# Recurrent gates as packed 64-row weight tiles, with staged spills and an earlier first gate eviction

**Profiler page.** How to read it: one execution, slowest core, us unless ns; L and a number is a source line. 1 busy time by engine, 2 the same in 40 slices (tenths; PEclk the granted TensorE clock), 3 DMA queues, 4 the chain that set the end, 5 groups by cost and what they waited for, 6 DMA issues and landing times.

```text
span 3209.8 us, 39658 instructions
## 1 busy us (share of the span) xinstructions
PE 3128.2 (97%) x15270; PEld 2489.6 (78%) x15270; DVE 1357.5 (42%) x1391; ACT 791.8 (25%) x1119; POOL 1048.5 (33%) x879
## 2 busy tenths in 40 slices
PE   8999999998999999999999999999999999999998
PEld 6776677895888888888767777886578888888886
DVE  7988864334431111113556556123665311111124
ACT  3005772014220101102343534113542201011011
POOL 3333323230333333333323333333353333333350
PEclk9999999999999999999999999999999999999999
DMA  3110012130111111111312121423031111111121
GB/s 137 46 41 31 2 49 70 46 111 1 46 49 50 46 53 46 46 52 46 111 50 79 62 72 53 166 68 138 27 119 51 47 46 51 49 47 53 46 66 53
DMA packets 50084, 194.33 MB, mean 61 GB/s; under 512 B 5680, under 2 KB 6320, under 8 KB 48560
## 3 DMA queue, kind: packets, MB, share of 16 engines
q1 hardware_dynamic: 43776, 152.50, 14.9%
q10 hardware_dynamic: 6192, 40.14, 3.3%
HBM read 171.12 MB, written 21.50 MB: 60 GB/s over the span
## 4 chain that ended last, share of the span: by engine, by line
PE 87%; DVE 8%; ACT 2%; issue 1%; DMA 1%; POOL 1%; SPq 0%; ACTq 0%; DVEq 0%; POOLq 0%
PE psum L443 70%; PE psum L834 3%; DVE cacc L1311 2%; PE psum L705 2%; PE psum L540 2%; PE psum L526 2%; PE psum L555 2%; PE psum L433 1%; PE psum L754 1%; PE psum L767 1%; PE psum L656 1%; DMA raw<-weights 1%; PE psum L781 1%; PE psum L636 1%; DVE P L1681 0%
## 5 line engine op out<-in xcount | busy, mean ns | idle before, releaser
L443 PE MATMUL psum<-A_hi,w_hi 128*128 128x512 f32 x2176 | 680.4, 394 | 18.4 <-DVE A_lo L1288 13.4
L443 PE MATMUL psum<-A_lo,w_hi 128*128 128x512 f32 x2176 | 671.4, 390 | 0.0
L443 PE MATMUL psum<-A_hi,w_lo 128*128 128x512 f32 x2176 | 671.0, 390 | 0.0
L359 POOL TENSOR_TENSOR small<-ident 128x1 f32<-128x1 f32 x250 | 62.7, 251 | 1831.6 <-PE psum L443 1783.7
L365 POOL TENSOR_TENSOR w_lo<-raw,w_hi 128x1024 fp32r<-128x1024 f32 x234 | 590.3, 2523 | 19.6
L443 PEld LDWEIGHTS psum<-A_hi,w_hi 128*128 128x128 f32 x2176 | 408.4, 188 | 113.4 <-issue 27.4
L443 PEld LDWEIGHTS psum<-A_lo,w_hi 128*128 128x128 f32 x2176 | 409.4, 188 | 85.5
L443 PEld LDWEIGHTS psum<-A_hi,w_lo 128*128 128x128 f32 x2176 | 409.1, 188 | 85.6
L443 PE MATMUL psum<-B_hi,w_hi 128*128 128x512 f32 x1472 | 455.1, 390 | 3.1 <-POOL w_lo L365 2.0
L443 PE MATMUL psum<-B_hi,w_lo 128*128 128x512 f32 x1472 | 453.2, 389 | 0.0
L443 PE MATMUL psum<-B_lo,w_hi 128*128 128x512 f32 x1408 | 433.6, 389 | 0.0
(11 more groups left out here) (237 smaller groups left out, 3156.6 us busy)
## 6 DMA issues: line engine op xcount, KB each, us to landing
raw<-weights SPq DMA_DIRECT2D x256, 512.0 KB, 3.5
gate_spill<-RU SPq DMA_DIRECT2D x16, 512.0 KB, 3.2
H<-x ACTq DMA_DIRECT2D x2, 2048.0 KB, 8.6
x_spill<-H ACTq DMA_DIRECT2D x1, 4096.0 KB, 13.1
R<-gate_spill ACTq DMA_DIRECT2D x8, 512.0 KB, 4.7
mixed_spill<-t ACTq DMA_DIRECT2D x8, 512.0 KB, 2.9
BE<-rel_bias ACTq DMA_DIRECT2D x8, 512.0 KB, 4.5
MIX<-mixed_spill ACTq DMA_DIRECT2D x1, 4096.0 KB, 14.6
```

Of the source, the lines that this page charges most:

```text
L443: last = pe.matmul(PJ[s][:, c:c + step], w[:, s, k, :], b[:, k, c:c + step], start=(k == 0 and i == 0), stop=(k == kblocks - 1 and i == 2))
```

**Old kernel.**

| what | value |
|---|---|
| time, median of 3 runs | 3212.73 us (3211.53 to 3214.88) |
| the profiled execution's own time | 3211.61 us |
| span of its profile | 3209.8 us |
| granted TensorE clock, mean | 0.994 of full speed |
| TensorE matmul busy | 3128.2 us, 97% of the span |
| VectorE busy | 1357.5 us, 42% |
| ScalarE busy | 791.8 us, 25% |
| GpSimd busy | 1048.5 us, 33% |
| chain that ended last, by engine | TensorE 87%, VectorE 8%, ScalarE 2%, issue 1%, DMA 1%, GpSimd 1% |
| of it on line 705 (gate products) | 2% of the span |

**Task.**

```python
D_MODEL = SEQ = 1024; N_REC_BLOCKS = 16; REC_BLOCK = 64
...
def block_diag_linear(u, w, b):
    """u: (B, S, C); w: (NB, bw, bw); b: (C)."""
    bsz, s, c = u.shape
    ub = u.reshape(bsz, s, N_REC_BLOCKS, REC_BLOCK)
    return jnp.einsum('bsnc,ncd->bsnd', ub, w).reshape(bsz, s, c) + b

def rg_lru(u, w_a, b_a, w_i, b_i, lam, reverse):
    """Real-gated linear recurrent unit over axis 1. u: (B, S, C)."""
    r_gate = jax.nn.sigmoid(block_diag_linear(u, w_a, b_a)).astype(jnp.float32)
    i_gate = jax.nn.sigmoid(block_diag_linear(u, w_i, b_i))
    log_a = -LRU_C * r_gate * jax.nn.softplus(-lam.astype(jnp.float32))
    a = jnp.exp(log_a)
    mult = jnp.sqrt(jnp.maximum(-jnp.expm1(2.0 * log_a), 0.0))
    bx = mult * (i_gate * u).astype(jnp.float32)

    def combine(c1, c2):
        a1, b1 = c1
        a2, b2 = c2
        return a1 * a2, a2 * b1 + b2

    _, h = lax.associative_scan(combine, (a, bx), axis=1, reverse=reverse)
    return h.astype(u.dtype)

def second_block(x, ln1_g, w_in, b_in, rpb, w_att_o, conv_w, conv_b, w_rg_a, b_rg_a,
              w_rg_i, b_rg_i, lru_lambda, w_rec_o, w_out, ln2_g, w_ff1, w_ff2, lnf_g):
    b, s, _ = x.shape
    for l in range(DEPTH):
        h = rms_norm(x, ln1_g[l])
        z = h @ w_in[l] + b_in[l]
        q, k, v, u, y_branch, g_att, g_rec = jnp.split(z, SPLITS, axis=-1)

        ...
        u = centred_depthwise_conv(u, conv_w[l], conv_b[l])
        h_fwd = rg_lru(u, w_rg_a[l, 0], b_rg_a[l, 0], w_rg_i[l, 0], b_rg_i[l, 0], lru_lambda[l, 0], False)
        h_bwd = rg_lru(u, w_rg_a[l, 1], b_rg_a[l, 1], w_rg_i[l, 1], b_rg_i[l, 1], lru_lambda[l, 1], True)
        y_rec = ((h_fwd + h_bwd) * jax.nn.gelu(y_branch)) @ w_rec_o[l]

        mixed = jax.nn.sigmoid(g_att) * y_att + jax.nn.sigmoid(g_rec) * y_rec
        x = x + mixed @ w_out[l]

        h2 = rms_norm(x, ln2_g[l])
        x = x + jnp.square(jax.nn.relu(h2 @ w_ff1[l])) @ w_ff2[l]
    return rms_norm(x, lnf_g)
```

**Change tried.** The two gates of one direction are packed into one weight tile. Its 64 rows of one block hold the weights of both gates side by side (64 columns each), so one direction takes four products of 64 rows x 128 columns x 512, two row halves by two sequence halves, where before two gates took four products of 128 x 128 x 512 with zeros off the block diagonal. The two row halves write to different PSUM banks. A short product of 64 columns goes ahead of each direction, into PSUM that is then overwritten. Each gate's sigmoid becomes two activations of 64 partitions. The second direction's products move behind the first half of the next job. The two spilled gates get staging buffers `GS` of their own in place of `RC`, so VectorE no longer waits there for the spill of the same turn. `B_hi` and `B_lo` of the turn before are made earlier, the first spilled gate is evicted ahead of the squares, and the second one ahead of the sum of the two scans.

```diff
--- before.py
+++ after.py
@@ -192,7 +192,8 @@
         R_ = [at(f"R{i}", o_h + KIB4 * (1 + i), [SEQ]) for i in range(2)]
         I_ = [at(f"I{i}", o_h + KIB4 * (3 + i), [SEQ]) for i in range(2)]
         Z_ = [at(f"Z{i}", o_h + KIB4 * (5 + i), [SEQ]) for i in range(2)]
-        WG = [at(f"WG{i}", o_h + KIB4 * 7 + 2048 * i, [4, P]) for i in range(2)]
+        WG = [at(f"WG{i}", o_h + KIB4 * 7 + 2048 * i, [2, P]) for i in range(2)]
+        GS = [at("GS0", o_b + 28672, [SEQ]), at("GS1", o_b + 61440, [SEQ])]
         MIX, GA = at("MIX", o_a, [KB, SEQ]), at("GA", o_a + 32768, [KB, SEQ])
 
 
@@ -298,7 +299,8 @@
             def spill_gate(m, s):
 
                 sp.wait_ge(free[s], 2 * m + (r0 + 2))
-                sp.dma_start(block_of(io["gate_spill"], m + KB * s), RC[:]).then_inc(S[f"g_out{s}"], 16)
+                staged = (RC, RU)[s] if isinstance(m, int) and m == KB - 1 else GS[s]
+                sp.dma_start(block_of(io["gate_spill"], m + KB * s), staged[:]).then_inc(S[f"g_out{s}"], 16)
 
             def load_gates(m, slot):
                 sp.dma_start(WG[slot][:].rearrange("p a b -> p (a b)"), io["w_gates"][m]).then_inc(S[f"wg{slot}"], 16)
@@ -320,7 +322,7 @@
             with sp.Fori(1, 4) as i:
                 for par_ in range(2):
                     m = 2 * i + par_
-                    sp.wait_ge(S["r_gates"], 4 * m - 4)
+                    sp.wait_ge(S["r_gates"], 2 * m - 2)
                     load_gates(m, par_)
                     for s in range(2):
                         load_round(2 * m + r0, s)
@@ -697,16 +699,18 @@
                 pe.wait_ge(S["r_conv"], m + 1)
                 pe.wait_ge(S[f"wg{slot}"], (m // 2 + 1) * 16 if isinstance(m, int) else wg_value)
                 for d in range(2):
-                    for g in range(2):
-                        if d or not first:
-
-                            pe.wait_ge(S["r_sig"], 4 * m + (2 * d + g - 1))
-                        for h in range(2):
-                            last = pe.matmul(PX[:, 1024 * g + HALF * h:1024 * g + HALF * h + HALF],
-                                             WG[slot][:, 2 * d + g, :], RU[:, HALF * h:HALF * h + HALF],
+                    if d or not first:
+
+                        pe.wait_ge(S["r_sig"], 4 * m + 2 * d)
+                    pe.matmul(PX[:, 0:DH], WG[slot][:, d, :], RU[:, 0:DH], start=True, stop=True)
+                    for h in range(2):
+                        for b in range(2):
+                            rows = slice(DH * b, DH * b + DH)
+                            last = pe.matmul(PX[:, 1024 * b + HALF * h:1024 * b + HALF * h + HALF],
+                                             WG[slot][rows, d, :], RU[rows, HALF * h:HALF * h + HALF],
                                              start=True, stop=True)
-                        last.then_inc(S["r_gates"], 1)
-                job(q + 1, 0, A)
+                    last.then_inc(S["r_gates"], 1)
+                    job(q + 1, 0, A, order=[[0, 1, 2, 3], [4, 5, 6, 7]][d])
                 job(q + 1, 1, A)
 
             rec_round(0, 0, first=True)
@@ -1114,12 +1118,17 @@
                 for d in range(2):
                     if not first:
                         act.wait_ge(S["r_scan"], 2 * m + (d - 1))
-                    act.wait_ge(S["r_gates"], 4 * m + (2 * d + 1))
-                    tallies["r_sig"](act.activation(R_[d][:], PX[:, 0:SEQ], ACT.Sigmoid, bias=pcol("b_rg_a", m + 8 * d)))
-                    act.wait_ge(S["r_gates"], 4 * m + (2 * d + 2))
-                    tallies["r_sig"](act.activation(I_[d][:], PX[:, 1024:2048], ACT.Sigmoid, bias=pcol("b_rg_i", m + 8 * d)))
+                    act.wait_ge(S["r_gates"], 2 * m + (d + 1))
+                    for to, name in ((R_[d], "b_rg_a"), (I_[d], "b_rg_i")):
+                        for b in range(2):
+                            rows = slice(DH * b, DH * b + DH)
+                            at_rows = rows if name == "b_rg_a" else slice(DH - DH * b, 2 * DH - DH * b)
+                            gate = act.activation(to[rows, :], PX[at_rows, 1024 * b:1024 * b + SEQ], ACT.Sigmoid,
+                                                  bias=pcol(name, m + 8 * d)[at_rows, :])
+                        tallies["r_sig"](gate)
+                    if d == 0 and not first:
+                        rec_out_hi(m - 1)
                 if not first:
-                    rec_out_hi(m - 1)
                     act.wait_ge(S["r_lo"], m)
                 for d in range(2):
                     chain(act.activation(Z_[d][:], R_[d][:], ACT.Tanh, scale=lru_c[:, bass.ds(m + 8 * d, 1)]))
@@ -1139,6 +1148,7 @@
             with loop(act, 1, KB, {tallies["r_y"]: 1, tallies["r_sig"]: 4, tallies["r_z"]: 4,
                                    tallies["r_root"]: 2, tallies["r_hi"]: 1, chain: 2}) as m:
                 rec_gates(m)
+            act.wait_ge(S["g_out0"], 16 * (KB - 1))
             rec_out_hi(KB - 1)
 
             act.dma_start(acc[:], io["std_spill"]).then_inc(S["std_in"], 16)
@@ -1581,8 +1591,6 @@
             def rec_conv(m):
 
                 q = 2 * m + ROUNDS["rec_in"]
-                if not (isinstance(m, int) and m == 0):
-                    dve.wait_ge(S["g_out1"], 16 * m)
                 take(q, 0, RC[:], rstd[:])
                 dve.wait_ge(free[0], q + 1)
                 chain(dve.tensor_scalar(RC[:], RC[:], pcol("b_in", m + B_U), None, ALU.add))
@@ -1603,26 +1611,30 @@
 
 
                 take(2 * m + ROUNDS["rec_in"], 1, T[0][:], rstd[:])
+                if not first:
+                    rec_out_lo(m - 1)
                 dve.wait_ge(S["r_sig"], 4 * m + 4)
                 for d in range(2):
                     chain(dve.tensor_tensor(I_[d][:], I_[d][:], RU[:], ALU.mult))
-                if not first:
-                    rec_out_lo(m - 1)
-
+
+                def take_gate(s):
+                    if not (first or last):
+                        dve.wait_ge(S[f"g_out{s}"], 16 * m)
+                    take(2 * m + (ROUNDS["rec_in"] + 1), s, ((RC, RU) if last else GS)[s][:], rstd[:])
+
+                take_gate(0)
                 for d in range(2):
                     dve.wait_ge(S["r_z"], 4 * m + (2 * d + 1))
                     tl["r_sq"](dve.scalar_tensor_tensor(Z_[d][:], T[2][:], 1.0, Z_[d][:], ALU.add, ALU.mult))
-                take(2 * m + (ROUNDS["rec_in"] + 1), 0, RC[:], rstd[:])
                 for d in range(2):
                     dve.wait_ge(S["r_root"], 2 * m + (d + 1))
                     chain(dve.tensor_tensor(I_[d][:], I_[d][:], Z_[d][:], ALU.mult))
                     way = slice(None, None, -1 if d else 1)
                     tl["r_scan"](dve.tensor_tensor_scan(Z_[d][:, way], R_[d][:, way], I_[d][:, way], 0.0, ALU.mult, ALU.add))
+                take_gate(1)
                 chain(dve.tensor_tensor(Z_[0][:], Z_[0][:], Z_[1][:], ALU.add))
                 dve.wait_ge(S["r_y"], m + 1)
                 tl["r_out"](dve.tensor_tensor(Z_[0][:], Z_[0][:], acc[:], ALU.mult))
-                dve.wait_ge(S["g_out0"], 16 * m + 16)
-                take(2 * m + (ROUNDS["rec_in"] + 1), 1, RC[:], rstd[:])
                 if not last:
                     rec_conv(m + 1)
 
@@ -1632,12 +1644,15 @@
             with loop(dve, 1, KB - 1, rec_per) as m:
                 rec_block(m)
             rec_block(KB - 1, last=True)
+            dve.wait_ge(S["g_out1"], 16 * (KB - 1))
             rec_out_lo(KB - 1)
 
 
             for m in range(KB):
                 s = m % 2
                 dve.wait_ge(S["g_sig"], m + 1)
+                if m == 0:
+                    dve.wait_ge(S["g_out1"], 16 * KB)
                 if m >= 2:
                     dve.wait_ge(S[f"mixed_out{s}"], 16 * (m // 2))
                 take(ROUNDS["rec_out"] + m // 2, s, T[1 + s][:], R_[s][:])
@@ -1829,6 +1844,7 @@
         u, d = tiles_of(up), down.reshape(FF_CHUNKS, D, D)
         return np.concatenate([part for c in range(FF_CHUNKS) for part in (u[KB * c:KB * c + KB], tiles_of(d[c]))])
 
+    swapped = lambda c: c.reshape(-1, 2, DH)[:, ::-1, :]
     w1, w2 = tiles_of(two("w_in")), tiles_of(two("w_in_2"))
     qkv = lambda w, *order: np.stack([w[i:i + 4] for i in order], 1).reshape(-1, P, D)
     att = np.concatenate([tiles_of(two("w_att_o_2")), np.zeros((KB, P, D // 2), np.float32)], 2)
@@ -1839,14 +1855,15 @@
         att, tiles_of(two("w_out_2")), ff(two("w_ff1_2"), two("w_ff2_2"))])
     cols = [i["norm_mix_g"], i["norm_x_g"], i["norm_mem_g"], i["norm_mlp_g"], i["norm_final_g"], i["ln1_g_2"], i["ln2_g_2"], i["lnf_g_2"],
             i["conv_w"], i["conv_b"], i["conv_ln_g"], i["conv_ln_b"], i["b_in_2"], i["conv_w_2"], i["conv_b_2"],
-            i["b_rg_a_2"], i["b_rg_i_2"], i["lru_lambda_2"]]
+            i["b_rg_a_2"], swapped(i["b_rg_i_2"]), i["lru_lambda_2"]]
     params = np.concatenate([c.reshape(-1, P) for c in cols]).T
-    gates = np.zeros((KB, P, 4, P), np.float32)
+    gates = np.zeros((KB, P, 2, P), np.float32)
```

(5 more changed lines are left out.)

**After the run.** About level: a run takes 0.36% more time than it did.

The changed kernel takes 3224.03 us (median of 6 runs, 3221.59 to 3227.19) against 3212.68 us before, a ratio of 1.0036, 95% interval 1.0024 to 1.0048: slower by some 11 us.

What follows compares the result with a forecast made beforehand. TensorE was taken to bound the recurrence only just, beside a ScalarE and VectorE loop. A turn falling about 2.3 us gives 18 to 19 us over eight, less some at the end: about 12 us, so 3200.5 us, range 3190 to 3210.

Steps and rivals of the forecast that it cites:

- TensorE's saving: Gate products on TensorE in each recurrence turn: 4.2 us with packed pairs side by side, 2.7 us less than before.
- TensorE's pace against the loop's: In the recurrence TensorE sets the pace only just, 50.4 us a turn; its saving counts only as far as the loop shortens.
- The length of the new loop: Gates through ScalarE and VectorE to the next gates: 14.2 us plus 33.9 us, 48.1 us, against 47.8 us on TensorE.
- Term one, the tanh: Loop's start: four activations per direction and half a job between directions put the tanh 14.2 us behind the gates, from 12.2.
- Term two, the spill: Loop from tanh to next gates: the spill wait of 4.76 us and some 0.3 us of issue go, 38.9 to 33.9 us.
- Term three: Loop from tanh to next gates: nothing added for GpSimd meeting VectorE; the old turn's durations were kept within the 33.9 us.
- The end: Behind the eighth turn: last output 3.2 us later, TensorE 2.7 us earlier, its wait growing from 1.1 to about 7 us.
- The way to the other side: Gate products on TensorE don't overlap and cost 7.5 us a turn, the end waits more: 3220 us; slower given 0.07.

**Why the prediction was wrong.**

Forecast were 3200.5 us (3190 to 3210) and a gain; the kernel took 3224.03 us, where it had taken 3212.68. **The main cause: the loop from one turn's gate products through ScalarE and VectorE to the next turn's convolved input takes 51.1 us in the changed kernel, more than the 50.4 us that TensorE took for a turn before, so the time saved on TensorE turned into waits.** Two things hold the loop there: eight half activations in place of four whole ones, and VectorE products that run into the subtractions by which GpSimd makes the low parts of the weights (its low splits). With one activation for each gate the turn was 48.75 us and the kernel 3204.93 us; with seven eighths of GpSimd's low splits left out, the turn was 48.18 us and the kernel 3197.91 us.

- *TensorE's saving, right for the gate products, half a microsecond too large for the turn.* The forecast was 4.2 us of gate products a turn in place of 6.9. Two short products of 0.17 us and two packed groups of 1.92 us were measured where TensorE doesn't wait: 4.2 us. But the large products then take 44.0 us (5.68 and 38.32) where they took 43.53, a quarter of a microsecond more behind each packed group, for a reason that no run shows. TensorE's own turn is 48.18 us and not 47.8, the saving 2.2 us. The four 64-row products of a group take little more than the time of two of 128 rows, 1.92 us against 1.72. The Trainium skill, page "TensorE: Matmul & The Clock Gate", section "Part 3: Packing small matmuls — row/col tiling", says that products placed on different tiles of the array run at the same time; the trace agrees, with 1.92 us for four products of 512 columns on two row halves, where four of 128 rows took half of 6.87 us.
- *TensorE's pace against the loop's, right in kind.* It was said that the saving counts only as far as the loop shrinks. Before, the loop took 49.9 us in a steady turn (gates from 1764.50, convolved input done at 1814.37), half a microsecond below TensorE's 50.4.
- *The length of the new loop, the step that failed.* The forecast was 48.1 us from gates to gates, 14.2 to the tanh and 33.9 from there; the changed kernel took 51.1, 15.0 and 36.1. Up to the convolved input that is 50.9 us (1769.69 to 1820.55). From stretch to stretch against the old steady turn: gates to tanh 15.0 us for 12.5, up 2.5; tanh to the first product behind the roots 11.7 for 12.2, down 0.5; from there through both scans 10.0 for 8.0, up 2.0; scans to the convolution 6.7 for 9.75, down 3.0. The sum is 1.0 us more.
- *Term one, the tanh, nearly right.* It was forecast 2.0 us later than before, at 14.2 us, and came 2.5 later, at 15.0; the half job between the directions took 5.67 us where 5.4 stood in the sum. A sigmoid of 64 partitions takes 1.12 us, one of 128 partitions took 1.11 us, so splitting each in two doubles its cost, and those of the second direction lie on the loop: with whole ones the turn fell by 2.3 us. That price was in the sum.
- *Term two, the spill, too large but without effect.* The forecast took 5.1 us off the 38.9 from tanh to gates, both read from one turn that had been disturbed. The steady turn next to it waits 3.7 us, but is shorter too: 37.4 us from the tanh to the convolved input, 33.7 without the wait. The two errors cancel.
- *Term three, put at nothing without a reason: GpSimd.* This is what made the 33.9 us into 36.1. The same VectorE product takes 1.23 us alone and 3.2 us when a low split of GpSimd is under way. In the changed kernel the splits fall on other instructions of the loop: 0.5 us less up to the first product behind the roots, 2.0 us more around the scans, 0.6 us more between the scans and the convolution, apart from the spill. Which part of the change moved them isn't shown: with the old gates and the moved evictions the product between the scans took 1.22 us. The forecast carried the old turn's durations over as if they were the instructions' own. With low splits cut short the changed kernel's loop fell to 45.6 us, and against the kernel before with the same cut the change gained 11.6 us. That this is close to the 12 us forecast is in part luck: the turn was 48.18 us, near the 48.1 of the sum, but set by TensorE and not by the loop. The Trainium skill, page "SBUF — State Buffer", section "Who interferes with whom", says that a VectorE instruction with two inputs in SBUF contends with a GpSimd instruction that reads SBUF, and that the one that starts first holds the other up; the trace agrees: products of two SBUF tiles went from 1.23 to 3.2 us, while an eviction with one input in PSUM took 1.23 us in the middle of a split (1788.18 us, the split from 1786.95 on).
- *The end, right.* The wait for the last output behind the eighth turn was to grow from 1.1 to about 7 us; it grew to 6.8.
- *The clock, not in the sum.* In the profiled run of the changed kernel TensorE dropped to the lower level behind several of its waits, and a packed group then took 3.7 us for 1.92. With useless products in the waits the clock held and the median was 3220.56 us, so this is some 3.5 to 4.7 us of the 11 (by the medians, and by the distances to the kernel before), with overlapping intervals.
- *The way to the other side, wrong.* Slower was given a chance of 0.07, for the case that the packed products failed to run side by side. They didn't fail; it was the loop.

Put together for the profiled run, whose span is 15.6 us longer: seven turns, from the packed products of the first to those of the eighth, 364 us for 355.6, are 8.4 us more, of which 4.5 are seven times the 0.65 us by which 51.05 is longer than 50.4; the rest is what four turns of over 52 us, where the clock fell or GpSimd met more instructions, cost above the disturbed turns of the kernel before. From the last gates to the last output it is 42.6 us for 39.2, 3.4 us more. Of the remaining 4 us, 1.2 lie ahead of the first packed product and 2.6 behind the last output, where the granted clock was 0.50 for 3.5 us; that costs half of it, 1.8 us, by an estimate.

Not settled: how the loss of the split form and of GpSimd's splits would be shared out in a kernel that had only one of them at a time, since each of the two cures alone made the kernel faster than before; and what the half job between the two directions costs the loop, since no run left it out of the packed form.

**What to carry to other kernels.**

Where two chains take nearly the same time, work out the second one instruction by instruction before shortening the first: here the second one had 0.5 us of slack and grew by 1.0, and a saving of 2.2 us a turn on TensorE became a loss. Packing two matrices into one tile saves TensorE rows, but where each half of an output then needs an activation of its own, that costs the same again: 1.12 us for 64 partitions, 1.11 for 128. Don't carry durations of VectorE products across a change that moves GpSimd's work: take the undisturbed length (1.23 us here) and add the meetings that the new order makes.

**What the runs showed of the hardware that was not expected.**

- A scan of 1024 columns takes 2.29 us alone and 3.17 us beside the GpSimd instruction of 1.04 us that makes the high part of a weight tile, also in the run with low splits cut short. The low split behind it ends later than it would alone: 4.24 us for 2.4, and cut to an eighth 2.31 us, 0.26 us past the scan's end, for 0.45. The next VectorE product then took 3.23 us beside the whole split and 1.30 beside the short one. That the split waits for the scan and the product for the split is read from these times.
- A TensorE wait of 1.73 us at about 1820 us was followed by full clock, and one of the same length at about 1922 us by the lower level (0.52 from 1923.30 to 1925.30 us) and a group of 3.60 us in place of 1.92.
- Behind a packed group of 64-row products the 24 large products of half a job took 5.68 us where 24 of them take 5.44 us on the average of a turn before (43.53 for 192).
